# A PEER block's expert gathers: GpSimd's staged, looped gather program written out, one index column per gather

**Profile.** One profiled execution on the slowest core, in us unless ns is written; L12 is line 12 of the kernel. 1 busy time (PEld: TensorE's weight loads), 2 busy tenths in 40 slices (PEclk: granted clock), 3 DMA queues, 4 the chain that ended last, 5 costly groups with the idle time before them and its releaser, 6 DMA issues.

```text
span 2341.7 us, 12519 instructions
## 1 busy us (share of the span) xinstructions
PE 853.7 (36%) x3440; PEld 531.6 (23%) x3440; DVE 1781.7 (76%) x1714; ACT 162.1 (7%) x264; POOL 1173.3 (50%) x646
## 2 busy tenths in 40 slices
PE   2779999999999989500000000000000000000000
PEld 1334555588884444200000000000000000000000
DVE  4545677775522247999999999998888988888897
ACT  2000022322110010000000000000000000000000
POOL 0001110000000004568686868688888788888885
PEclk7879998999889999755555555555555555555555
DMA  8999992032236419889998989898999999999997
GB/s 309 334 324 407 412 407 80 28 128 89 90 126 251 153 46 400 339 352 423 360 400 351 385 337 376 337 368 349 399 395 386 418 385 382 383 391 382 382 385 302
DMA packets 144396, 734.91 MB, mean 314 GB/s; under 512 B 11904, under 2 KB 14272, under 8 KB 69216
## 3 DMA queue, kind: packets, MB, share of 16 engines
q0 software_dynamic: 82944, 604.02, 64.2%
q1 hardware_dynamic: 61312, 130.28, 15.4%
q10 hardware_dynamic: 96, 0.03, 0.0%
HBM read 732.15 MB, written 2.13 MB: 314 GB/s over the span
## 4 chain that ended last, share of the span: by engine, by line
DVE 32%; PE 28%; DMA 14%; POOL 12%; issue 11%; SPq 1%; ACT 1%; DVEq 1%; POOLq 0%; ACTq 0%
DVE ACC L1210 17%; PE PS L327 10%; POOL RING L313 10%; PE PS L593 5%; DMA RING<-in_peer_u,M 5%; DVE RING L1207 4%; DMA RING<-in_ada_w 4%; DMA RING<-in_peer_v,M 3%; POOL M L313 2%; PE PS L577 2%; PE PS L570 1%; DMA RING<-in_wq 1%; PE PS L654 1%; PE PS L548 1%; PE PS L368 1%
## 5 line engine op out<-in xcount | busy, mean ns | idle before, releaser
L1210 DVE SCALAR_TENSOR_TENSOR ACC<-RING,M,ACC 128x2048 f32<-128x2048 f32 x224 | 527.5, 2355 | 66.0 <-DMA RING<-in_peer_v,M 28.1
L1207 DVE SCALAR_TENSOR_TENSOR RING<-RING,H 128x2048 f32<-128x2048 f32 x224 | 508.3, 2292 | 59.7 <-DMA RING<-in_peer_u,M 56.3
L313 POOL DMA_INDIRECT RING<-in_peer_v,M x224 | 481.4, 2149 | 86.6 <-issue 60.6
L313 POOL DMA_INDIRECT RING<-in_peer_u,M x224 | 429.9, 1919 | 94.8 <-issue 60.7
L327 PE MATMUL PS<-RING,HT 128*128 128x512 f32 (+1 forms) x704 | 299.0, 584 | 6.2 <-DMA RING<-in_wq 5.8
L307 POOL COPY M<-M 128x8 uint32 x64 | 103.3, 1614 | 344.6 <-DVEq L1238 239.5
L289 POOL DMA_DIRECT2D RING<-in_ada_w x48 | 25.5, 532 | 322.2 <-PE PS L368 178.3
L327 PEld LDWEIGHTS PS<-RING,HT 128*128 128x128 f32 x704 | 134.7, 193 | 162.1 <-issue 150.5
L890 DVE SCALAR_TENSOR_TENSOR ACC<-RING,COL,ACC 128x2048 f32<-128x2048 f32 x45 | 105.8, 2352 | 53.4 <-DMA RING<-in_ada_w 53.2
L593 PE MATMUL PS<-RING,HT 128*128 128x512 f32 x256 | 114.8, 610 | 0.7 <-ACT HT L800 0.7
L299 POOL DMA_DIRECT2D RING<-in_ada_w x16 | 8.4, 528 | 181.4 <-DVE M L993 134.5
(11 more groups left out here) (254 smaller groups left out, 1366.0 us busy)
## 6 DMA issues: line engine op xcount, KB each, us to landing
RING<-in_ada_w POOLq DMA_DIRECT2D x64, 1024.0 KB, 7.8
RING<-in_w_in SPq DMA_DIRECT2D x40, 1024.0 KB, 14.4
RING<-in_ada_w SPq DMA_DIRECT2D x64, 512.0 KB, 5.9
RING<-in_w_out SPq DMA_DIRECT2D x16, 1024.0 KB, 12.8
RING<-in_wq SPq DMA_DIRECT2D x16, 1024.0 KB, 5.1
XW<-in_x SPq DMA_DIRECT2D x2, 2048.0 KB, 8.6
RING<-in_peer_u,M POOLq DMA_INDIRECT x224, 8.9
RING<-in_peer_v,M POOLq DMA_INDIRECT x224, 7.1
```

The lines of the kernel that those rows point to most:

```text
L313: pool.indirect_dma_start(gslot[s], None, table, bass.IndirectOffsetOnAxis(ap=estage[:, half, s:s + 1], axis=0),).then_inc(g_slot[s], 16)
L1207: v.scalar_tensor_tensor(gslot[s], gslot[s], 1.0, h3[:, t, :], ALU.mult, ALU.mult, accum_out=dots[:, t, ds(i * NW + s, 1)]).then_inc(S["us ...
L1210: v.scalar_tensor_tensor(acc[t], gslot[s], dots[:, t, ds(i * NW + s, 1)], acc[t], ALU.mult, ALU.add).then_inc(S["used"], 1)
```

**Old kernel.**

| What | Value |
|---|---|
| Median of 3 runs | 2344.09 us (2340.48 to 2346.09) |
| The profiled execution, its own time | 2343.87 us |
| Its span | 2341.7 us |
| VectorE busy | 1781.7 us, 76% |
| GpSimd busy | 1173.3 us, 50%, 646 instructions |
| L1210, 256 in all | 527.5 + 75.6 us |
| L1207, 256 in all | 508.3 + 73.4 us |
| L313 gathers, 512 in all | 481.4 + 429.9 + 64.0 + 57.1 us |
| L307 index copies | 103.3 us x64, mean 1614 ns |
| Software DMA queue (the gathers) | 604.02 MB, 64.2% of the 16 engines' span |
| DMA rate in slices 17 to 40 of 40 | 302 to 423 GB/s |

**Task.**

```python
def peer_ffn(h, w_q, sub_keys, expert_u, expert_v):
    q = (h @ w_q).reshape(bsz, seq, PEER_HEADS, 2, PEER_QK_HALF)
    scores = jnp.einsum("bshpd,hpnd->bshpn", q, sub_keys)
    s_top, i_top = lax.top_k(scores, PEER_TOPK)
    ...
    s_fin, pos = lax.top_k(cand, PEER_TOPK)
    e_idx = jnp.take_along_axis(cand_idx, pos, axis=-1)
    gate = jax.nn.softmax(s_fin, axis=-1)
    ...
    def block(args):                      # 128 tokens at a time
        hx, ei, gi = args
        u_sel = expert_u[ei]              # (128 tokens, 128 picks, 2048)
        act = jax.nn.gelu(jnp.einsum("tkd,td->tk", u_sel, hx), approximate=False) * gi
        return jnp.einsum("tk,tkd->td", act, expert_v[ei])
```

**Patch.** The staging tile, its copies, the two loop levels and their registers, and the semaphores `staged` and `slot_open` go. All 512 gathers stand one after the other in GpSimd's program, with constants in their waits, and each takes its indices from its own column of `eidx`. The wait for a select is made once for 32 columns, in the u passes. VectorE's program is as before.

```diff
-        estage = M[:, 6656:6672].bitcast(u32).rearrange("p (w s) -> p w s", w=2)
...
-                with pool.Fori(0, 8) as i:
-                    pool.wait_ge(S[f"idx{t}_ready"], i + 1)
-                    for half in range(2):
-                        pool.wait_ge(S["used"], i * 16 + (128 * ps + 8 * half + 1))
-                        nc.gpsimd.tensor_copy(estage[:, half, :], eidx[:, t, ds(i * 16 + 8 * half, 8)])\
-                            .then_inc(S["staged"], 1)
-                        pool.wait_ge(S["staged"], i * 2 + (16 * ps + half + 1))
-                        for s in range(NW):
-                            pool.wait_ge(S["used"], i * 16 + (128 * ps + 8 * half + s + 1))
-                            pool.sem_inc(S["slot_open"], 1)
-                            pool.indirect_dma_start(
-                                gslot[s], None, table,
-                                bass.IndirectOffsetOnAxis(ap=estage[:, half, s:s + 1], axis=0),
-                            ).then_inc(g_slot[s], 16)
+                for j in range(NSEL):
+                    if j % 32 == 0 and ps % 2 == 0:
+                        pool.wait_ge(S[f"idx{t}_ready"], j // 16 + 2)
+                    pool.wait_ge(S["used"], NSEL * ps + j + 1)
+                    pool.indirect_dma_start(
+                        gslot[j % NW], None, table,
+                        bass.IndirectOffsetOnAxis(ap=eidx[:, t, j:j + 1], axis=0),
+                    ).then_inc(g_slot[j % NW], 16)
```

More of the change, by code:

```diff
@@ L160, in build @@
             x2_done x2_sumsq x2_std h2_done h2T_ps h2T_sb q00_ps q_done0 q_done1 qT_ps0 qT_ps1 qT_sb0 qT_sb1 sc_ps0 sc_ps1 sc_used sc1_sb sm_in sm_exp
-            idx0_ready idx1_ready dots_done act_ready used staged slot_open ring_open x_out out_sumsq out_var out_std out_ready stored""".split()
+            idx0_ready idx1_ready dots_done act_ready used  ring_open x_out out_sumsq out_var out_std out_ready stored""".split()
         S = {n: sem(n) for n in names}
```

**After the run.** Faster: a run takes 2.6% less time than it did.

The changed kernel took 2284.42 us (median of four runs, 2282.93 to 2286.79); the kernel before, timed beside it, 2345.09 us. The ratio is 0.9741, 95% interval 0.9716 to 0.9765: 61 us faster, where 50 us were forecast.

A forecast was written before the change was run, and what follows sets the result against it. GpSimd and VectorE were taken to pace each other; without the waits 2344 - 72 = 2272 us, but transfers limit the gain to 40 us plus some 10 us earlier, about 50 us: likeliest 2294 us, between 2264 and 2330 us.

The forecast's parts named there:

- GpSimd, which issues the gathers, is slower than VectorE: Expert part: eight gathers take GpSimd 22.90 us between index copies, VectorE 19.7 us; VectorE stands still up to 3.1 us.
- Nearly all of the 71.5 us of waits for rows go: VectorE's waits for gathered rows, 43.4 + 28.1 us, nearly all vanish: 2344 - 72 = 2272 us before the transfers' share.
- The transfers take some of that back: DMA limit: 2.62 instead of 2.76 us per gather, so roughly 290 gathers after 1560 us gain 0.14 us each, 40 us.
- Some 10 us more come from before 1560 us: Gathers before 1560 us, where VectorE's selects already let GpSimd catch up, add some 10 us of gain.
- The removed stretch is the copy and what follows it, 2.62 us: GpSimd, per eight gathers: 2.62 us and a slightly long first gather go, leaving 19.9 us, almost VectorE's own pace.
- The other side: Fetching 512 straight-line gathers beside full DMA engines adds 0.35 us each, ending about 2360 us; slower by over 0.2%: 0.07.

**Why the prediction was right, and which of its sizes were off.**

The main cause is the 64 index copies in GpSimd's program, each waited for by the gather behind it. The changed kernel takes 2284.4 us, a ratio of 0.974 to the kernel before. With the copies alone put back into the straight-line program it took 2342.8 us, a ratio of 0.997. With the loops kept and the copies left out (the same sixteen index columns used again) it took 2279.0 us, 0.971. With one copy per sixteen gathers instead of eight it took 2315.2 us, 0.985: half the loss.

- **GpSimd, which issues the gathers, is slower than VectorE, which works off their rows and waits for them.** Right, but the two paces were misread, and the difference between them was smaller than 22.90 - 19.7 = 3.2 us. The 22.90 us between two index copies are one of GpSimd's longer turns of eight gathers; in the last v pass turns of about 19.5 us come between, and the mean is 21.6 us. The 19.7 us for VectorE are 9.84 / 4 x 8, but the 9.84 us end with the fourth multiply and leave out the gap behind it. A multiply of a v pass starts every (9.84 - 2.35) / 3 = 2.50 us, and once in eight, where VectorE's own loop turns, after 2.89 us: 7 x 2.50 + 2.89 = 20.4 us. After the change both engines take 20.36 us for eight.
- **Nearly all of the 71.5 us of waits for rows go.** They fell to 13.3 us, by 58.2 us, close to the measured 61 us.
- **The transfers take some of that back: at most 400 GB/s, 2.62 us a gather instead of 2.76.** This term was mis-sized at both ends. Before, the last two passes took not 2.76 but 2.65 (u) and 2.70 us (v) for a gather: 380 GB/s was the rate from 1560 to 1800 us, and from 1800 to 2150 us it was 389 to 395 GB/s. After, they took 2.44 and 2.54 us. The limit of 400 GB/s was drawn from a DMA share of 0.95 as if that measured what was left; after the change the last stretches ran at 416 to 422 GB/s with a share of 1.01. So from the 97th row of the first v pass (1552 us before) to the end the lead grew from 9.4 to 60.7 us, by 51 us, where 40 us were forecast; the sum of 50 us became 61 us. The transfers do bind now in the u passes: with half of each row left out the changed kernel took 2254.1 us, and VectorE's step in a u pass fell from 2.50 to 2.22 us. In the v passes it is VectorE itself that binds. The Trainium skill ("DMA: Bandwidth & Descriptors", section "Where 436 GB/s comes from") puts the ceiling of the ports at 435 GB/s, which the trace's 422 GB/s stays under. It also puts the HBM side of a core at about 358 GB/s, a stack's 716 GB/s divided by its two cores, and says that this binds for transfers between HBM and SBUF; this program runs on one core alone, and its trace passes 358 GB/s by 64 GB/s for hundreds of us. The measurement decides.
- **Some 10 us more come from before 1560 us, where the selects let GpSimd catch up.** That it catches up is right: in the first v pass, with its 16 copies, the lead grew by under 2 us. The size was luck. The lead was 10.6 us at the end of that pass (1624.8 against 1635.4 us), and 9 us of it arose in the first u pass, where the copies are not the cause: with the copies put back that pass ended at 1263.1 us, as early as without them (1263.4 us), and with half of each row left out it ended at 1254.3 us in both kernels. The other variants with whole rows ended it anywhere from 1256.2 to 1270.8 us, each in one trace, and runs of one and the same kernel lie up to 14 us apart. What moves it isn't shown.
- **The removed stretch is the copy and what follows it, 2.62 us.** Right for the turns in which VectorE waits: 22.90 us against 20.36 us. But it isn't all work. With the copies left in place and nobody waiting for them the kernel took 2305.5 us, a ratio of 0.982. In the last v pass they then cost almost nothing (326.5 us against 325.3 us without any), in the last u pass half of what waited copies cost (329.4 us, between 312.5 and 348.2). The rest is the wait: it lets the next gather start just too late. In that v pass the gather behind a copy started 0.06 us after VectorE's multiply and took 0.96 us; with the wait it started 0.17 us after, and took 3.02 us.
- **The other side: a straight line of 512 gathers is slow to fetch.** It wasn't. The gap between gathers stayed 0.30 us, and the intervals of the straight program and of the one with loops and no copies meet (0.9716 to 0.9765 and 0.9679 to 0.9741).

That full DMA engines aren't what the change relieved is shown by halving the bytes on both sides: 2314.7 and 2254.1 us, still 60.6 us apart. What stays open is the 0.28% by which the straight program with copies beats the looped one. In the looped one the first gather follows its copy after 0.84 us, in the straight one after 0.27 us, but that isn't where the time is: the straight one leads by 9.3 us at the end of the first u pass and by 2.6 us at the end of the last v pass.

**What to carry to other kernels.**

When an engine feeds a ring that another drains at nearly the same pace, a small instruction in the feeder's order can cost a full step of the drain, not its own length. Here a copy that takes 0.2 us undisturbed made many turns of eight gathers 2.5 to 3 us longer, and on average over the last two passes 1.3 us (v) to 1.7 us (u). Read the period of each engine over many turns of the ring, from start to start, and compare the two; one turn can be far from the mean. Half the staging gave half the loss, and taking the indices from where they lie gave all of it back. Don't read a DMA share of 0.95 as a cap 5% away: the same queue went from 380 to 422 GB/s once it was fed.

**What the runs showed of the hardware.**

The length of a GpSimd copy or gather depends on what VectorE is doing. Two copies in the timeline of the kernel before, the first released by the end of one of VectorE's instructions, the second just ahead of the start of one:

```profile
1513.51 0.19 POOL L307 COPY M<-M 128x8 uint32 x1 [11.65 <-DVE ACC L1210]
...
2166.60 0.20 POOL L307 COPY M<-M 128x8 uint32 x1
2166.66 9.84 DVE L1210 SCALAR_TENSOR_TENSOR ACC<-RING,M,ACC 128x2048 f32<-128x2048 f32 x4 [0.87 <-DMA RING<-in_peer_v,M]
```

They take 0.19 and 0.20 us. A copy that starts well inside one of VectorE's multiplies, 0.15 us or more after its start, lasts until that multiply is over. There are 248 of them in the traces with copies, counted where VectorE takes row after row, and all end 0.04 to 0.06 us after the end of a multiply, whatever their own length (1.44 to 2.19 us; 1.78 us in most turns). The gathers show how narrow the opening is. In the v passes of all traces, the 33 gathers that started within 0.09 us of the start of a multiply took 0.93 to 0.98 us, and the 53 that started 0.10 to 0.29 us after it took 2.87 to 3.08 us, into the next multiply; in the u passes the change lies at about 0.04 us. In the steady stream of a v pass each gather takes 2.19 us and, with the 0.30 us ahead of it, one VectorE step of 2.50 us.

The Trainium skill ("SBUF — State Buffer", section "Who interferes with whom") says that a VectorE instruction with two inputs in SBUF contends with a GpSimd instruction that reads SBUF, and that the second to issue blocks until the first is done. The trace agrees for the copies: both of VectorE's multiplies read two SBUF tiles, and with the copies put back into the straight program one copy ended at 2030.43 us (2028.67 + 1.76), just ahead of VectorE's next multiply at 2030.54 us. By that rule a gather, which reads its index column, waits for its turn as the copy does. The times above fit that, with one limit: a gather of a v pass that starts less than 0.1 us after the multiply still gets through. That it is the reading of the index column that has to wait, and that it comes at the gather's start, is argued and not shown by itself.
